# RWKV layers of a hybrid decoder step: keys and b made on VectorE, head norm and bonus as filling work of the scan

### Which function is being tuned?

```
r, k, v  = xr @ Wr, xk @ Wk, xv @ Wv
a        = sigmoid(a0 + (xa @ a1) @ a2);   decay = exp(-exp(w_log))
if v_first is None: v_first = v            # layer 0
else: v = v + (v_first - v) * sigmoid(v0 + (xv @ v1) @ v2)
g        = sigmoid(xg @ g1) @ g2
kk       = l2norm(heads(k * k_k));         k = k * (1 + (a - 1) * k_a)
# scan over tokens, 16 heads of 64:
#   sa = S kk;  S = S * decay - sa (kk * a)^T + v k^T;  o = S r
o        = headnorm(o) * lnx_w + lnx_b     # mean and variance over a head's 64
bonus    = sum_head(r * k * r_k) * v
out      = ((o + bonus) * g) @ Wo
```

### What was edited?

- `a_lin` moves ahead of the v slab's second pair of evacuations on ScalarE.
- On VectorE the normed keys are made first, into H (before: into S[4] after the keys), then the keys, then b. The running sums are made in two and six tiles instead of four and four, with the low parts of the slabs put after the second tile and after all.
- GpSimd's products of K and B with exp(+) go to VectorE, after the last r slab's low part and ahead of the two small copies. GpSimd only mixes v in layer 3 (`mixed_values`), with v_first loaded into S[4] instead of H, once the keys of layer 3 are made. VectorE waits for it (`v_mixed`) before it overwrites S[4] with the exclusive decay's product.
- The bonus products go to S[6]; their sums over the heads are five units (four chunks of 512 columns, the samples' 256) of the first fill, `bonus(j)`, which also adds lnx_b to the bonus.
- The head norm is made per chunk, `post(j, n)`, three units each: mean and square sums on TensorE; centring, four products, the cast to A1 and the difference to A5 on VectorE; square, logarithm and exponential on ScalarE. Chunks 0 to 2 and the samples (n = 4) are filling work; chunk 3 comes after the scan, beside the last state's transposes.
- The output projection waits for all five parts (`mixer_out`), and takes its first slab tile by tile of the output, not of the input. The high part of the first output slab is made within the last fill, its low part too.

```diff
                     yield from chain(j, 2)
-                    yield from chain(j, 3)
-
-                yield from in_turn(chunks(), sample_pair(j, 3))
+                    yield from in_turn(chain(j, 3), post(j, 2))
+
+                def samples_then_post():
+                    yield from sample_pair(j, 3)
+                    yield "unit"
+                    yield from post(j, NCH)
+
+                yield from in_turn(chunks(), samples_then_post())
+                yield from in_turn(post(j, 3), last_state())
...
+            def post(j, n):
+
+                w, a = (512, 0) if n < NCH else (256, 1024)
+                if n < NCH:
+                    pe.wait_ge(drained["scalar"], mark["chain", j, n] + 1)
+                else:
+                    pe.wait_ge(drained["vector"], mark["sample_o", j] + 1)
+                b = spare()
+                pe.wait_ge(*freed(b))
+                yield "last"
+                mm = nc.tensor.matmul(bk[b][:, 0:w].rearrange("p (c t) -> p c t", c=KC), bones[:, :], S[5][:, :, columns(n)],
+                                      start=True, stop=True)
+                mm.then_inc(filled["vector"], 1)
+                mark["mean", j, n] = result("vector", b)
+                yield "unit"
+                pe.wait_ge(sem("square_ready"), after(pe, "square_ready"))
+                b = spare()
+                pe.wait_ge(*freed(b))
+                yield "last"
+                mm = nc.tensor.matmul(bk[b][:, 0:w], bones[:, :], flat("A6")[:, a:a + w], start=True, stop=True)
+                mm.then_inc(filled["scalar"], 1)
+                result("scalar", b)
+                yield "unit"
+                yield "unit"
...
@@ -1913,15 +1957,15 @@
                     evac(hidden[0][0:32, :], m=32)
                 project(S[3], 4, 0)
                 head_rstd(S[7], 1.0, 0)
-                project(S[3], 4, 1)
                 act.wait_ge(sem("mix_split"), after(act, "mix_split", 3 * KC))
                 for c in range(KC):
                     ins = fn(S[2][:, c, :], S[1][:, c, :], ACT.Identity, bias=omka[:, j, c:c + 1], scale=pcol("k_a", j, c))
                 ins.then_inc(signal("a_lin"), 1)
+                project(S[3], 4, 1)
                 if j:
                     act.wait_ge(sem("v_first_kept"), 16)
-                    act.wait_ge(sem("shift_saved"), after(act, "shift_saved", 2))
-                    act.dma_start(H, A["v_first"].rearrange("(c p) t -> p c t", p=P)).then_inc(sem("v_first_back"), 16)
+                    act.wait_ge(sem("keys_made"), after(act, "keys_made", 2) + 1)
+                    act.dma_start(S[4], A["v_first"].rearrange("(c p) t -> p c t", p=P)).then_inc(sem("v_first_back"), 16)
                 project(S[3], 4, 2)
...
+                def samples_then_post():
+                    yield from sample_pair(j, 3)
+                    first = plan.index(("rwo", j, 0))
+                    assert hi_slot(first) == 0
+                    split_hi(first)
+                    yield
+                    yield from post(j, NCH)
...
+            def post(j, n):
+
+                w, a = (512, 0) if n < NCH else (256, 1024)
+                scratch = flat("A6")
+                act.wait_ge(drained["vector"], mark["mean", j, n] + 1)
+                x = scratch[:, a:a + w].rearrange("p (c t) -> p c t", c=KC)
+                fn(x, S[5][:, :, chunk(n) if n < NCH else slice(NPR, T)], ACT.Square).then_inc(signal("square_ready"), 1)
+                yield
+                act.wait_ge(filled["scalar"], take())
+                if 0 < n < NCH:
+                    act.wait_ge(sem("norm_free"), NCH * j + n)
+                r = scratch[:, a + w:a + 2 * w]
+                fn(r, psb()[:, 0:w], ACT.Ln, bias=eps[:, 1:2], scale=1.0 / 64).then_inc(drained["scalar"], 1)
+                act.wait_ge(drained["scalar"], n_taken["n"])
+                fn(r, r, ACT.Exp, scale=-0.5).then_inc(signal("norm_rstd"), 1)
+                mark["norm_rstd", j, n] = told["norm_rstd"]
+                act.wait_ge(sem("norm_rstd"), told["norm_rstd"])
...
@@ -2601,67 +2677,52 @@
                 dve.wait_ge(filled["scalar"], mark[("k", j), KC - 1] + 1)
                 split_mix(2, "SQ", "A8", {3: 5, KC: 6})
                 K, B, Vv, R = S[2], S[1], S[3], S[5]
+                dve.wait_ge(sem("shift_saved"), after(dve, "shift_saved"))
+                dve.wait_ge(sem("rk_ready"), after(dve, "rk_ready"))
+                for c in range(KC):
+                    ins = stt(H[:, c, :], S[4][:, c, :], pcol("k_k", j, c), S[7][:, c, :])
+                ins.then_inc(signal("vector_chain"), 1)
                 dve.wait_ge(sem("a_lin"), after(dve, "a_lin"))
                 tt(K, S[4], K).then_inc(signal("keys_made"), 1)
                 split_lo(slabs[7])
-                dve.wait_ge(sem("rk_ready"), after(dve, "rk_ready"))
-                dve.wait_ge(sem("keys_made"), told["keys_made"])
-                for c in range(KC):
-                    ins = stt(S[4][:, c, :], S[4][:, c, :], pcol("k_k", j, c), S[7][:, c, :])
-                ins.then_inc(signal("vector_chain"), 1)
-                split_lo(slabs[8])
                 dve.wait_ge(sem("vector_chain"), told["vector_chain"])
-                stt(B, B, -1.0, S[4]).then_inc(signal("keys_made"), 1)
+                stt(B, B, -1.0, H).then_inc(signal("keys_made"), 1)
                 if not j:
                     dve.wait_ge(sem("masks_ready"), after(dve, "masks_ready"))
-                for c in range(4):
-                    V.tensor_tensor_scan(S[7][:, c, :], seg64[:, :], S[6][:, c, :], 0.0, ALU.mult, ALU.add)
-                split_lo(slabs[9])
-                for c in range(4, KC):
+                for c in range(KC):
+                    if c == 2:
+                        split_lo(slabs[8])
                     ins = V.tensor_tensor_scan(S[7][:, c, :], seg64[:, :], S[6][:, c, :], 0.0, ALU.mult, ALU.add)
                 ins.then_inc(signal("vector_chain"), 1)
+                split_lo(slabs[9])
                 dve.wait_ge(sem("vector_chain"), told["vector_chain"])
                 tt(S[6], S[7], S[6], ALU.subtract).then_inc(signal("ge_ready"), 1)
                 split_lo(slabs[10])
                 dve.wait_ge(sem("e_excl"), after(dve, "e_excl"))
-                tt(S[4], S[4], S[6]).then_inc(signal("a_done"), 1)
+                if j:
+                    dve.wait_ge(sem("v_mixed"), after(dve, "v_mixed"))
+                tt(S[4], H, S[6]).then_inc(signal("a_done"), 1)
                 split_lo(slabs[11])
+                dve.wait_ge(sem("keys_made"), told["keys_made"])
+                dve.wait_ge(sem("e_neg"), after(dve, "e_neg"))
+                tt(K, K, S[6]).then_inc(signal("keys_scaled"), 1)
+                tt(B, B, S[6]).then_inc(signal("keys_scaled"), 1)
                 dve.wait_ge(sem("e_incl"), after(dve, "e_incl"))
                 V.tensor_copy(dec64, S[7][:, :, CH - 1:NPR:CH])
                 V.tensor_copy(els[:, :, :], seqs(S[7])[:, :, :, NT - 1])
-                dve.wait_ge(sem("shift_saved"), after(dve, "shift_saved"))
                 for c in range(KC):
                     dve.wait_ge(drained["scalar"], mark[("r", j), c] + 1)
...
-                    stt(H[:, c, :], R[:, c, :], pcol("r_k", j, c), K[:, c, :]).then_inc(signal("bonus_product"), 1)
-                for c in range(KC):
...
+                    stt(S[6][:, c, :], R[:, c, :], pcol("r_k", j, c), K[:, c, :]).then_inc(signal("bonus_product"), 1)
+                invert64(0, first_fill(j))
...
-                gated_out(S[5], plan.index(("rwo", j, 0)))
+                for m in range(1, 4):
+                    split_lo(plan.index(("rwo", j, m)))
...
+            def bonus(j):
+
+                for n in range(NCH + 1):
+                    w = 512 if n < NCH else 256
+                    dve.wait_ge(filled["vector"], take())
+                    x = S[7][:, :, columns(n)]
+                    tt(x, psb()[:, 0:w].rearrange("p (c t) -> p c t", c=KC), S[3][:, :, columns(n)]).then_inc(drained["vector"], 1)
+                    dve.wait_ge(drained["vector"], n_taken["n"])
+                    tt(x, x, over_time("lnx_b", j, w), ALU.add).then_inc(signal("bonus_made"), 1)
+                    yield
+                dve.wait_ge(sem("bonus_made"), told["bonus_made"])
+
+            def post(j, n):
+
+                w, a = (512, 512) if n < NCH else (256, 1280)
+                o = S[5][:, :, columns(n)]
+                dve.wait_ge(filled["vector"], take())
+                stt(o, psb()[:, 0:w].rearrange("p (c t) -> p c t", c=KC), -1.0 / 64, o, ALU.mult, ALU.add).then_inc(drained["vector"], 1)
+                dve.wait_ge(drained["vector"], n_taken["n"])
+                yield
+                yield
+                dve.wait_ge(sem("norm_rstd"), mark["norm_rstd", j, n])
+                tt(o, o, flat("A6")[:, a:a + w].rearrange("p (c t) -> p c t", c=KC)).then_inc(signal("norm_free" if n < NCH else "vector_chain"), 1)
```

(54 more changed lines are left out.)

153 lines of the change are left out of this document (58 added, 95 removed).

### Where does the old version spend its time?

The page is one execution under the profiler, slowest core; times in us unless marked ns, Lnnn a source line. Parts: engine busy times, 40 slices in busy tenths (PEclk is TensorE's granted clock), DMA queues, the critical chain, the costliest instruction groups (busy, mean ns, idle before and its releaser), DMA issues.

```text
span 2316.3 us, 54804 instructions
## 1 busy us (share of the span) xinstructions
PE 2045.1 (88%) x23495; PEld 1890.1 (82%) x23495; DVE 1485.1 (64%) x2217; ACT 972.4 (42%) x1659; POOL 575.7 (25%) x938
## 2 busy tenths in 40 slices
PE   4989986999999787899989697999988899779997
PEld 3878866999878776799989676999867788569997
DVE  4685445897367456499555665897376754458963
ACT  3641133555356403455435324555345311435543
POOL 8010000463024211145201550354000500004530
PEclk9989998999989888999999899999989899989999
DMA  3430122455424323255434253354424101224542
GB/s 99 150 104 22 32 68 73 131 166 171 130 85 134 90 82 89 91 165 164 157 123 155 83 162 109 127 165 155 135 87 148 46 22 32 68 73 156 166 157 78
DMA packets 272112, 257.77 MB, mean 111 GB/s; under 512 B 30708, under 2 KB 267222, under 8 KB 271870
## 3 DMA queue, kind: packets, MB, share of 16 engines
q1 hardware_dynamic: 221472, 219.49, 29.7%
q10 hardware_dynamic: 45870, 20.44, 3.3%
q0 software_dynamic: 4528, 14.33, 2.3%
HBM read 235.69 MB, written 18.54 MB: 110 GB/s over the span
## 4 chain that ended last, share of the span: by engine, by line
PE 51%; DVE 7%; ACT 3%; issue 2%; POOL 0%; ACTq 0%; DMA 0%; DVEq 0%; POOLq 0%
PE wide L533 6%; PE bank L533 6%; PE wide L534 6%; PE wide L535 6%; PE bank L534 6%; PE bank L535 6%; DVE arena L2442 3%; PE wide L544 2%; ACT arena L1700 1%; DVE arena L2439 1%; PE wide L756 1%; PE wide L741 1%; PE wide L753 1%; ACT w_hi L1700 1%; PE wide L484 1%
## 5 line engine op out<-in xcount | busy, mean ns | idle before, releaser
L2442 DVE TENSOR_TENSOR w_lo<-ring,w_hi 128x2048 fp32r<-128x2048 f32 (+1 forms) x208 | 472.5, 2274 | 292.0 <-ACT w_hi L1700 289.5
L533 PE MATMUL wide<-arena_rounded,w_hi 128*128 128x288 f32 x1632 | 495.9, 304 | 60.8 <-DVE arena_rounded L2442 47.7
L533 PE MATMUL bank<-arena_rounded,w_hi 128*128 128x288 f32 x1632 | 494.6, 303 | 25.0 <-issue 25.0
L534 PE MATMUL bank<-arena_rounded,w_hi 128*128 128x288 f32 x1632 | 489.2, 300 | 0.0
L534 PE MATMUL wide<-arena_rounded,w_hi 128*128 128x288 f32 x1632 | 488.8, 299 | 0.0
L535 PE MATMUL bank<-arena_rounded,w_lo 128*128 128x288 f32 x1632 | 487.9, 299 | 0.0
L535 PE MATMUL wide<-arena_rounded,w_lo 128*128 128x288 f32 x1632 | 487.3, 299 | 0.0
L1700 ACT ACTIVATE w_hi<-ring 128x2048 fp32r<-128x2048 f32 (+1 forms) x208 | 391.3, 1883 | 138.0 <-PE bank L535 71.4
L533 PEld LDWEIGHTS wide<-arena_rounded,w_hi 128*128 128x128 f32 x1632 | 313.6, 192 | 71.9 <-issue 67.1
L533 PEld LDWEIGHTS bank<-arena_rounded,w_hi 128*128 128x128 f32 x1632 | 314.3, 193 | 26.9 <-issue 26.0
L534 PEld LDWEIGHTS bank<-arena_rounded,w_hi 128*128 128x128 f32 x1632 | 314.3, 193 | 0.6
(11 more groups left out here) (483 smaller groups left out, 2713.1 us busy)
## 6 DMA issues: line engine op xcount, KB each, us to landing
ring<-in_ffn_w_up SPq DMA_DIRECT2D x88, 1024.0 KB, 5.1
ring<-in_ffn_w_down SPq DMA_DIRECT2D x32, 896.0 KB, 4.7
ring<-in_rwkv_w_rkv SPq DMA_DIRECT2D x24, 1024.0 KB, 5.2
ring<-in_ffn_w_down SPq DMA_DIRECT2D x16, 1024.0 KB, 5.2
ring<-in_gdn_w_in SPq DMA_DIRECT2D x16, 1024.0 KB, 5.8
ring<-in_hgrn_w_in SPq DMA_DIRECT2D x16, 1024.0 KB, 5.4
ring<-in_rwkv_w_o SPq DMA_DIRECT2D x8, 1024.0 KB, 5.8
sraw<-in_state_rwkv_wkv POOLq DMA_DIRECT2D x32, 128.0 KB, 3.0
```

The costliest lines, as they stand in the source:

```text
L533: nc.tensor.matmul(out, wh, xh, start=first, stop=False)
L534: nc.tensor.matmul(out, wh, xl, start=False, stop=False)
L2442: return V.tensor_tensor(out, a, b, op)
```

### How fast was the old version?

| | |
|---|---|
| runs | 2320.0, 2329.25, 2330.2 us |
| profiled execution | 2318.11 us, span 2316.3 us |
| mean granted TensorE clock | 0.937 of 2.4 GHz |
| busy: TensorE, VectorE, ScalarE, GpSimd | 2045.1, 1485.1, 972.4, 575.7 us |
| weight slab of the RWKV projections, issue to landing | 5.2 us (output slabs 5.8) |
| v_first back from memory, issue to landing | 9.0 us |

### What was predicted before the run?

TensorE was taken as the bound, busy 2045.1 of 2316.3 us. Layer 0: -18.7 + 9.9 + 6 - 18.5 = -21.3; layer 3: -20.9; together -42, so 2284 us, own range 2268 to 2300, with rivals 2262 to 2312.

### What happened to the run time?

New time over old: 0.985, so faster.

The changed kernel takes 2295.8 us (median of four runs, 2294.7 to 2301.5) beside 2329.7 of the kernel before on the same chip: a ratio of 0.985, 95% interval 0.982 to 0.988. Two later comparisons gave 0.983 (0.979 to 0.987) and 0.983 (0.981 to 0.986), that is 34 to 41 us less. The forecast was 2284, with 2262 to 2312 as its range.

A forecast was written before the change was run, and what follows sets the result against it.

The forecast's parts named there:

- Head, layer 0: Before layer 0's scan: reordered operands let the scan start at 154.6 instead of 173.3, 18.7 us less.
- Head, layer 3: Before layer 3's scan, beside the value mixing: scan start 1825.3 instead of 1843.6, 18.3 us less.
- The new wait `v_mixed`: Layer 3's head: VectorE holds the exclusive decay's product until the values are mixed; product until 1809.6.
- The collision: Layer 3's head: one VectorE low part waits 2.6 us for GpSimd, which ends at about 1805.
- TensorE's work in the scan: Bonus, mean and square sums moved into the scan add 9.9 us of TensorE load a layer.
- Stalls: Waits of TensorE in the scan: 6 us a layer, bounds -5 (old holes filled) and +20.
- The 3.2 us at ScalarE's queue: Scan's end: state copies, DMA issues and a high part make the last chunk's update 3.2 us late.
- The 1 us for each closing block: In the scan: VectorE's closing blocks (4.0 us each) stall TensorE 1 us for each of three.
- Tail: After the scan: one chunk's norm, 12 us, instead of 30.5 us over all columns; 18.5 us less a layer.
- The scan did not swallow the gain: Rival 1: stalls in the scan swallow everything from 27 us a layer; at 36 the time is 2347; chance 0.06.
- Filling nearly free: Rival 4: old holes take 5 us, blocks stall nothing, -11 a layer, 2262 us; chance 0.15.
- an anchor: Start of the sum: runs and profile lie around 2324; 2276 against the profile, 2287 against the median, hence 2284.

The follow-up runs named there:

- after: The changed kernel, unedited, against the kernel before: 2295.8 us, ratio 0.985; run again 2292.6 and 2288.3 us.
- after's second profile: The changed kernel, unedited, run and profiled a second time: 2292.6 us.
- three operations fewer: Changed kernel without VectorE's lnx_w multiplication, bonus addition and gate multiplication in the closing blocks of chunks 0 to 2 and the samples: 2291.8 us, ratio 0.983.
- the head alone: Kernel before with only the head's edits, bonus sums and head norm left where they were: 2301.7 us, ratio 0.988.

### Why the prediction came out

- **Head, layer 0** (-18.7; -18.3). Every step is there: the line in a directly behind the key norms, no hole ahead of the last v slab, no 1.2 GHz behind it, copies of 0.2 us, and the scan 89.6 us after the first k slab (88.8 forecast: 154.6 less 65.8). The parts, each taken back alone: line in a 7.5, keys on GpSimd 3.5, bonus sums 4.1; 3.2 us of the 18.3 are in none of them alone.
- **Head, layer 3** (-18.3; -17.0). The new wait `v_mixed` is real. VectorE, then GpSimd in order of time, in after:

```profile
1804.81 2.29 DVE L2518 TENSOR_TENSOR w_lo<-ring,w_hi 128x2048 fp32r<-128x2048 f32 x1 [12.24 <-ACT w_hi L1744]
1812.26 2.56 DVE L2518 TENSOR_TENSOR arena<-arena 128x2304 f32<-128x2304 f32 x1 [5.15 <-POOL arena L3645]
```
```profile
1794.40 5.11 POOL L3641 TENSOR_TENSOR arena<-arena 128x2304 f32<-128x2304 f32 x1 [100.46 <-ACT arena L1744]
1799.59 5.18 POOL L3643 TENSOR_TENSOR arena<-arena 128x2304 f32<-128x2304 f32 x1
1804.85 7.30 POOL L3645 TENSOR_TENSOR arena<-arena 128x2304 f32<-128x2304 f32 x1
```

  The collision came, but with the other loser: the low part began 0.04 us ahead of GpSimd's last product and kept its 2.29 us, and the product took 7.30. GpSimd ends at 1812.2; less the 3.0 us by which layer 3's first k slab began later that is 1809.1 and not 1805. Of these 4 us some 2 are the collision; the other 2 are the value gate, out at 1791.2 on the same reckoning and not at 1789. VectorE waits 5.15 us for GpSimd, TensorE has a hole of 2.0 us ahead of the last r slab (3.1 in after's second profile), and the head comes out 1.3 us longer than forecast.
- **TensorE's work in the scan** (+9.9; about +12.4). The forecast took 0.86 us per 512 columns from sums that follow one another. Issued a second time on the spot they do cost 0.84. Single ones, woven between 64-column products, would cost 12.4 x 512 / 5888 = 1.08 if all of the growth is theirs; that it is, no run shows.
- **Stalls** (+6; +0.7). The 3.2 us at ScalarE's queue are there (3.70 and 3.64 in the first profile, 3.7 on the mean). The 1 us for each closing block is not: three operations fewer gave nothing back. The other holes shrank by 3.0 us, so old holes were filled, which the forecast had as a bound and not as its value; taking the bonus sums out brought 2.3 us of holes back.
- **The clock in the scan** (not forecast; +4.0). Half of it stands behind the hole at ScalarE's queue. With it the forecast's scan (15.9) comes out near the 17.1 measured although it had too little for TensorE's work, too much for stalls and nothing for the clock: that is luck.
- **Tail** (-18.5; -19.4). The chain of one chunk is as listed (its terms add up to 11.0, not 11.1), at 2.4 GHz where two matmuls had been priced at 1.2. The forecast missed that the state's DMA issues do more than cover the square sum: the logarithm starts at 345.77, 0.7 us after the sum ends.
- **Rivals.** The scan did not swallow the gain: VectorE has idle time in it and waits for TensorE, as the earlier trace rows said. "Filling nearly free" fell too; beside the head alone (2301.7 us), weaving the norm and bonus in brought some 10 us: 23 us a layer off tail and head for 17 us of scan.
- **From profile to median.** The forecast took an anchor between the profiled 2318 and the median 2329. The terms, -40 us, belong to the median: 2329.7 less 40 is 2290, within the 2288 to 2296 measured. The sum set against the median alone (2287) was nearer; the anchor took another 3 us off.

### What carries over to other kernels?

Filling work that goes to the engine that is already the bound is paid nearly in full (here about 12.4 us of work, 3.0 of them in holes that stood open before): price it by its own instructions where they will stand, and count as gain only the tail that it empties. Ask of each queue near the end of a stage what stands ahead of the one move that the next stage waits for; here two DMA issues and an early weight split cost 3 us a layer, and up to 2 more at the lower clock behind them, and had room a few us later. And before explaining a difference of a few us between two profiles, profile the same program again.

### What did the runs show of the hardware?

The granted clock falls behind the hole at ScalarE's queue in every profiled scan that has it, and at some other places of a scan in some executions and not in others. The 5 us ahead of one of these others and the stretch itself, in layer 0 and then at the same distance from the scan's start in layer 3 of after's first profile:

```profile
172.00:177.00 5.00, 4.66 (x189) 4.23 (x190) 1.90 (x5) 0.38 (x1) 0.00 (x0) 0.99 0.01 3
177.00:187.20 10.20, 10.20 (x101) 6.62 (x100) 4.88 (x10) 0.00 (x0) 0.00 (x0) 0.50 0.01 3
1839.00:1844.00 5.00, 4.39 (x183) 3.94 (x180) 1.83 (x5) 0.38 (x1) 0.00 (x0) 1.00 0.01 3
1844.00:1854.00 10.00, 10.00 (x172) 6.38 (x169) 8.05 (x15) 0.00 (x0) 0.00 (x0) 1.00 0.01 3
```

TensorE was a little busier ahead of the stretch that ran at 1.2 GHz than ahead of the other. The places repeat: beside the hole's own, 160 to 179 us behind the scan's start, they are mostly 12 to 17, 35 to 49 and 121 to 131, over all kernels here; a scan spends 0 to 27 us at 1.2 GHz, which is worth up to 14 us. Why one of these three is hit in one execution and spared in the next stays open. After's scans are hit more than before's on the mean (16.5 us against 8.5): 4.0 of the 8.0 us stand behind the hole, the rest stays open too.
